# Input projection: x and weights multiplied as loaded, in plain fp32, in place of products of high and low fp32r parts

## The chip, the cores and the metric

The kernel runs on the 8 NeuronCores of one Trainium2 chip. Each core has its own TensorE (PE, with weight loads shown apart as PEld), VectorE (DVE), ScalarE (ACT), GpSimd (POOL) and SyncE (SP), and 16 DMA engines. The 8 cores share no data while they run. The metric is device time in microseconds (us) of the slowest core, the median of several runs.

## What is computed

One inference step of a one-layer decoder trunk for a prompt of 1024 positions and 8 sample sequences of 8. Each core takes one 128-position slice of the prompt, with all that came before it, and one sample sequence: 1032 columns. The part that changes is the first lines of a layer:

```python
xn = rmsnorm(x, norm_mix)
h = xn @ w_in
pa, pb, pc, pg = ...   # columns of h: branches A, B and C, and the gates
```

`w_in` has 1024 rows. 26 blocks of 128 of its columns feed the three branches (RWKV-7 mixing, stick-breaking attention, dilated attention); the other 24 blocks are gates, which a later stage multiplies. Everything is fp32.

## The kernel before

Stages run one after another with a barrier between them: `stage_project`, stick-breaking, dilated, `stage_delta` (the RWKV recurrence, and the gates' projection at its end), a short finish, `stage_dense`. Time is spent on one core as if it were alone.

**Projection.** `stage_project` goes through 26 tiles in the fixed list `order`; a tile is one block of 128 columns of `w_in`, times x over the columns that it needs (`span`, cut by `chunks`). Tiles 0 to 6, 8, 10, 12, 14, 24 and 25 are wide: three pieces of 344 or 346 columns, by 8 blocks of 128 contraction rows (k), 24 products. Tiles 20 and 22 have two pieces of 326 and 324, tiles 16 and 18 one of 266; tiles 7, 9 and 11 have one of 204, tile 13 one of 142, and tiles 15, 17, 19, 21 and 23 one of 138, with 8 products for each piece. That is 312 products of 344 or 346 columns, 48 of 266 to 326 and 72 of 138 to 204: 432.

**High and low parts.** A weight tile comes in two halves of 256 KB (`wt`, four rooms). ACT rounds each half to fp32r (`wh`, line 487), POOL subtracts (`wl`, line 173). ACT and DVE do the same with x (`xh`, line 523, `xl`, line 561). One product is three fp32r matmuls (lines 179 to 181): high weights by low x, high by high, low by high. A tile starts on PE when both of its halves are split (`pj_wh`, `pj_wl`).

**Around the tiles.** In tile 0, PE takes turns with the sums of squares for the norm (line 458, plain fp32, `ones` as weights): ACT squares odd k, POOL even k. The norm's factor is put in as DVE reads a tile out of PSUM (line 630, "evacuates" it). PSUM holds two tiles, so tile n waits until DVE has evacuated tile n-2 (`ev`). For the RWKV tiles ACT and DVE then mix neighbouring positions (lines 540 to 542 and 637). From tile 8 on, each of three pairs of heads is prepared in between: after tiles 8, 14 and 20, six plain fp32 matmuls (line 425) through two banks that ACT empties with sigmoids (497), upon which DVE makes a running sum (590 to 599); after tiles 9, 15 and 21, three more matmuls (438) through the same two banks, which DVE empties (603); then a chain on DVE with a reciprocal (611), exponentials from ACT (512 to 514) and six multiplications (615 to 624).

**Later use.** `xh` and `xl` of the core's own 138 columns go to DRAM (`g.xown`), and `stage_delta` loads them into `x2` for the gates, whose products stay split.

Of the kernel before, what the change touches and what calls it, by code (L numbers as in the profile page):

```python
# [229 lines left out]
def build(nc, a, outs):  # L230
    with ExitStack() as ctx:
# [15 lines left out]
        g.xown = [nc.dram_tensor(f"scr_{n}", (P, KT, W), F32, kind="Internal").ap() for n in ("xh", "xl")]  # L247
# [31 lines left out]
def stage_project(g):  # L279
# [44 lines left out]
    with ExitStack() as ctx:  # L324
        sb = lambda name, shape, dt=F32: ctx.enter_context(nc.sbuf_tensor(f"pj_{name}", shape, dt))
        xh, xl = sb("xh", [P, KT, TP]), sb("xl", [P, KT, TP])
        HK, ROOMS = KT // 2, 4
        wt = sb("wt", [P, ROOMS, HK, P])
        half = lambda t, m: t[:, m // 2 % 2, HK * (m % 2):HK * (m % 2 + 1)]
        wh, wl = sb("wh", [P, 2, KT, P]), sb("wl", [P, 2, KT, P])  # L330
# [13 lines left out]
        names = ("c", "p", "wa", "sh", "own", "z", "xh", "xl", "sq", "sqp", "sum", "mean", "root", "inv", "nl", "lt", "om",  # L344
                 "wh", "wl", "mm", "ev", "ma", "mix", "th", "use", "lx", "tk", "kk", "e1", "rt", "cut", "cu", "mids",
# [4 lines left out]
        with nc.Block() as block:  # L350
            @block.sync
            def _(eng):
# [17 lines left out]
                eng.wait_ge(s["xl"], KT + 1)  # L370
                for dst, src in zip(g.xown, (xh, xl)):
                    eng.dma_start(dst, src[:, :, W0:T]).then_inc(s["own"], 16)
# [11 lines left out]
                eng.wait_ge(s["own"], 32)  # L384

            @block.gpsimd
            def _(eng):
                def weights(m):
                    eng.wait_ge(s["wh"], m + 1)
                    low(eng, half(wl, m), wt[:, m % ROOMS], half(wh, m)).then_inc(s["wl"], 1)  # L390

# [3 lines left out]
                for k in range(0, KT, 2):  # L395
                    eng.wait_ge(s_x[k], 16)
                    if k >= 2:
                        eng.wait_ge(s["sum"], k - 1)
                    eng.tensor_tensor(sq(k), xs(k), xs(k), ALU.mult).then_inc(s["sqp"], 1)
                    if k == 0:  # L400
                        weights(0)
                        weights(1)
                for m in range(2, 2 * NTILE):
                    weights(m)

            @block.tensor
            def _(eng):
# [36 lines left out]
                for n, t in enumerate(order):  # L444
                    b = n % 2
                    eng.wait_ge(s["wl"], 2 * n + 2)
                    eng.wait_ge(s["wh"], 2 * n + 2)
                    if n >= 2:
                        eng.wait_ge(s["ev"], n - 1)
                    if n == 0:  # L450
                        eng.wait_ge(s["c"], 32)
                        for k in range(KT):
# [8 lines left out]
                            eng.wait_ge(s["xl"], k + 2)  # L461
                            for c, (c0, m) in enumerate(CHP):
                                mm = product(nc, g.ps[:, c, 0:m], (wh[:, b, k, :], wl[:, b, k, :]),
                                             (xh[:, k, c0:c0 + m], xl[:, k, c0:c0 + m]), k == 0, k == KT - 1)
                    else:
                        if n == 1:
                            eng.wait_ge(s["mean"], 1)
                        for c, (c0, m) in enumerate(chunks(t)):
                            for k in range(KT):
                                mm = product(nc, g.ps[:, 3 * b + c, 0:m], (wh[:, b, k, :], wl[:, b, k, :]),  # L470
                                             (xh[:, k, c0:c0 + m], xl[:, k, c0:c0 + m]), k == 0, k == KT - 1)
# [4 lines left out]
            def _(eng):  # L476
# [3 lines left out]

                def weights(n):
                    if n < NTILE:
                        if n >= 2:
                            eng.wait_ge(s["mm"], n - 1)
                        for m in (2 * n, 2 * n + 1):
                            eng.wait_ge(s_wt[m % ROOMS], 16 * (m // ROOMS + 1))
                            nc.scalar.copy(half(wh, m).bitcast(F32R), wt[:, m % ROOMS]).then_inc(s["wh"], 1)  # L487
# [1698 lines left out]
```

## Time and profile before

| | us |
|---|---|
| median of 3 runs | 1068.14 (1065.7 to 1069.18) |
| the profiled execution, slowest core | 1074.12 |
| its span, first to last instruction (core 5) | 1072.3 |
| spans of the other cores | 1027.8 to 1062.0 |
| PE busy in the span | 780.5 (73%) |
| DVE, ACT, POOL busy | 490.7, 350.6, 298.8 |

The profile is of core 5. The projection is the stretch from 0 to 303 us of its span. A row of a timeline gives start, duration, engine, line, operation, output<-inputs and shape; "x6" means six instructions merged; square brackets hold idle time just before and what ended it. Starts of consecutive matmuls, not their durations, tell what one costs, since a matmul's record runs on while the next has begun. The granted clock (PEclk) is TensorE's: 1.00 is 2.4 GHz, and 0.5, the only other level in the records, 1.2 GHz; a stretch with both has a mean between.

### The profile page before, as it was taken

To read this page: it belongs to the slowest core of one execution; us is meant where nothing else is said; L and a number is where in the kernel's file an instruction comes from. 1 tells how busy PE (TensorE), PEld (TensorE's weight loads), DVE (VectorE), ACT (ScalarE), POOL (GpSimd) and SP (SyncE) were. 2 spreads that over 40 slices of the span, in tenths; PEclk is the share of its full clock that TensorE was granted. 3 is DMA by queue.
4 is the path that set the end of the run, shared out by engine and by line. 5 is a ranking of instruction groups with operands and counts; after the bars stand their busy time and mean duration, and the time that the engine had idled before them with its cause. 6 is when DMAs were issued, how large, how long until landed. Compare 5 with 4: busy or idle time off the path is not lost. (4 is left out here: it accounts for less than half of the span.)

```text
span 1072.3 us, 22401 instructions; the slowest of 8 cores (1027.8 to 1072.3 us)
## 1 busy us (share of the span) xinstructions
PE 780.5 (73%) x9745; PEld 700.4 (65%) x9745; DVE 490.7 (46%) x961; ACT 350.6 (33%) x577; POOL 298.8 (28%) x325
## 2 busy tenths in 40 slices
PE   0999989868942279627858788879933877777696
PEld 0799969767941159214657678769923876666695
DVE  0452245373621140204434344344632767777765
ACT  1532243344224260203012112123531445555543
POOL 2322312242127100000010000006812246666662
PEclk9999979776975585766777677798965988888888
DMA  7112211121526200060040000005719345554461
GB/s 223 38 41 60 60 40 40 59 70 52 60 80 207 59 2 1 0 205 40 1 136 4 4 5 4 5 4 160 242 32 327 101 153 153 155 153 151 147 216 39
DMA packets 39049, 94.52 MB, mean 88 GB/s; under 512 B 4948, under 2 KB 15700, under 8 KB 38776
## 3 DMA queue, kind: packets, MB, share of 16 engines
q1 hardware_dynamic: 34488, 80.33, 24.8%
q0 software_dynamic: 2560, 8.39, 2.6%
q10 hardware_dynamic: 1904, 4.38, 1.7%
q8 instruction: 77, 1.26, 0.5%
q14 instruction: 20, 0.16, 0.1%
HBM read 90.41 MB, written 5.41 MB: 89 GB/s over the span
## 5 line engine op out<-in xcount | busy, mean ns | idle before, releaser
L179 PE MATMUL ps<-pj_xl,pj_wh 128*128 128x344 f32 (+7 forms) x432 | 145.3, 336 | 15.0 <-DVE cv L630 7.1
L180 PE MATMUL ps<-pj_xh,pj_wh 128*128 128x344 f32 (+7 forms) x432 | 140.8, 326 | 0.0
L181 PE MATMUL ps<-pj_xh,pj_wl 128*128 128x344 f32 (+7 forms) x432 | 140.5, 325 | 0.0
L193 PE MATMUL ps<-de_n,de_wh 128*128 128x276 f32 x352 | 105.4, 388 | 38.2 <-DVE de_wl L173 35.5
L173 POOL TENSOR_TENSOR de_wl<-de_wt,de_wh 128x1024 fp32r<-128x1024 f32 (+1 forms) x38 | 94.4, 2488 | 108.5 <-ACT de_wh L1930 108.5
L173 POOL TENSOR_TENSOR pj_wl<-pj_wt,pj_wh 128x512 fp32r<-128x512 f32 x52 | 70.2, 1370 | 175.3 <-ACT pj_wh L487 174.9
L193 PEld LDWEIGHTS ps<-de_n,de_wh 128*128 128x128 f32 x352 | 78.6, 223 | 42.2 <-issue 40.3
L179 PEld LDWEIGHTS ps<-pj_xl,pj_wh 128*128 128x128 f32 x432 | 88.0, 204 | 20.9 <-issue 13.7
L180 PEld LDWEIGHTS ps<-pj_xh,pj_wh 128*128 128x128 f32 x432 | 87.9, 204 | 1.6 <-issue 0.9
L173 DVE TENSOR_TENSOR de_wl<-de_wt,de_wh 128x1024 fp32r<-128x1024 f32 (+1 forms) x38 | 57.0, 1499 | 68.5 <-ACT de_wh L1930 68.4
L181 PEld LDWEIGHTS ps<-pj_xh,pj_wl 128*128 128x128 f32 x432 | 87.9, 204 | 0.0
L194 PE MATMUL ps<-de_n,de_wl 128*128 128x138 f32 x352 | 87.7, 249 | 0.0
L194 PEld LDWEIGHTS ps<-de_n,de_wl 128*128 128x128 f32 x352 | 79.6, 226 | 0.0
L1930 ACT CAST de_wh<-de_wt 128x1024 fp32r<-128x1024 f32 (+1 forms) x76 | 73.9, 1017 | 15.9 <-DMA de_wt<-in_w_out 15.9
L487 ACT CAST pj_wh<-pj_wt 128x512 fp32r<-128x512 f32 x52 | 29.5, 615 | 107.7 <-PE ps L181 107.7
L193 PE MATMUL ps<-de_a,de_wh 128*128 128x276 f32 x176 | 46.9, 358 | 6.1 <-POOL de_a L173 3.1
L193 PE MATMUL ps<-dl_x,dl_gh 128*128 128x276 f32 x192 | 49.1, 349 | 1.9 <-POOL dl_gl L173 1.3
L1359 POOL COPY dl_ti<-cf 128x192 f32<-128x192 f32 (+1 forms) x9 | 3.4, 378 | 149.5 <-DVE dl_uf L1688 149.5
L173 POOL TENSOR_TENSOR dl_gl<-dl_gt,dl_gh 128x1024 fp32r<-128x1024 f32 x12 | 32.7, 2730 | 43.3 <-ACT dl_gh L185 43.3
L194 PE MATMUL ps<-dl_x,dl_gl 128*128 128x138 f32 x192 | 44.4, 231 | 0.0
L1403 PE MATMUL ps<-dl_tz,dl_ti 32*32 32x32 f32 x1836 | 33.2, 217 | 15.4 <-issue 14.0
L709 POOL DMA_INDIRECT sb_pages<-in_pool,sb_rows x32 | 31.9, 998 | 41.3 <-DVE sb_rows L790 32.9
(351 smaller groups left out, 1703.4 us busy)
## 6 DMA issues: line engine op xcount, KB each, us to landing
de_wt<-in_w_up SPq DMA_DIRECT2D x44, 512.0 KB, 4.3
pj_wt<-in_w_in SPq DMA_DIRECT2D x52, 256.0 KB, 2.8
dl_gt<-in_w_in SPq DMA_DIRECT2D x24, 512.0 KB, 4.7
de_wt<-in_w_down SPq DMA_DIRECT2D x16, 512.0 KB, 4.5
de_wt<-in_w_out SPq DMA_DIRECT2D x8, 512.0 KB, 11.0
de_wb<-in_wbr SPq DMA_DIRECT2D x4, 768.0 KB, 15.5
de_wt<-in_w_down SPq DMA_DIRECT2D x8, 384.0 KB, 3.4
out_w<-in_win SPq DMA_DIRECT2D x1, 2040.0 KB, 21.7
```

The lines of the kernel that those rows point to most:

```text
L173: return eng.tensor_tensor(dst.bitcast(F32R), x, xh, ALU.subtract)
L179: nc.tensor.matmul(out, wh, xl, start=start, stop=False)
L180: nc.tensor.matmul(out, wh, xh, start=False, stop=False)
L181: return nc.tensor.matmul(out, wl, xh, start=False, stop=stop)
L193: nc.tensor.matmul(out, w[0].bitcast(F32R), pair, start=start, stop=stop, skip_group_check=True)
L194: return nc.tensor.matmul(out[:, n:2 * n], w[1].bitcast(F32R), pair[:, 0:n], start=False, stop=stop, skip_group_check=True)
L487: nc.scalar.copy(half(wh, m).bitcast(F32R), wt[:, m % ROOMS]).then_inc(s["wh"], 1)
L709: eng.indirect_dma_start(g.pages[:, n, :], None, a["pool"], bass.IndirectOffsetOnAxis(ap=g.rows[:, n:n + 1], axis=0)).then_inc(g.s_pg[n // ...
L1359: eng.tensor_copy(small(ti[:, gi % 2], gi), ident).then_inc(s["ti"], 1)
L1403: mm = nc.tensor.matmul(g.ps[rows, bank(what, gi, l), block_of(c, p)], lhs, rhs, start=True, stop=True)
L1930: nc.scalar.copy(wh[:, c % NWH, 0:m].bitcast(F32R), wt[:, c % NWT, 0:m]).then_inc(s["wh"], 1)
```

## The change

The projection multiplies `xn` (x times the norm's weight, fp32, written by the same ACT instruction that made `xh`) by the weights as they land. One product is one plain fp32 matmul. ACT's and POOL's passes over the weights and DVE's `xl` are gone; a weight tile comes in one DMA of 512 KB, with four rooms for whole tiles, and its first matmul waits for that DMA alone. One array, `xn`, goes to DRAM for the gates; `stage_delta` loads it and ACT and DVE split it there.

```diff
@@ stage_project
-        xh, xl = sb("xh", [P, KT, TP]), sb("xl", [P, KT, TP])
+        xn = sb("xn", [P, KT, TP])
...
+                    if n >= ROOMS:
+                        eng.wait_ge(s["mm"], n - ROOMS + 1)
+                    eng.dma_start(wt[:, n % ROOMS], a["w_in"][t]).then_inc(s_wt[n % ROOMS], 16)
...
-                for m in range(2, 2 * NTILE):
-                    weights(m)
...
-                    eng.wait_ge(s["wl"], 2 * n + 2)
-                    eng.wait_ge(s["wh"], 2 * n + 2)
+                    eng.wait_ge(s_wt[n % ROOMS], 16 * (n // ROOMS + 1))
...
-                                mm = product(nc, g.ps[:, 3 * b + c, 0:m], (wh[:, b, k, :], wl[:, b, k, :]),
-                                             (xh[:, k, c0:c0 + m], xl[:, k, c0:c0 + m]), k == 0, k == KT - 1)
+                                mm = nc.tensor.matmul(g.ps[:, 3 * b + c, 0:m], wt[:, n % ROOMS, k, :], xn[:, k, c0:c0 + m],
+                                                      start=(k == 0), stop=(k == KT - 1))
...
-                    weights(n + 2)
@@ stage_delta, SP, ACT, DVE
-                for i, src in enumerate(g.xown):
-                    eng.dma_start(x2[:, :, i, :], src).then_inc(s["xo"], 16)
+                eng.dma_start(xg[:, :, :], g.xown).then_inc(s["xo"], 16)
...
+                eng.wait_ge(s["xo"], 16)
+                high_scalar(nc, x2[:, :, 0, :], xg[:, :, :]).then_inc(s["xh"], 1)
                 for m in range(len(BATCHES) + 1):
...
                 link(V_.memset(st[:, :, :], 0.0))
+                eng.wait_ge(s["xh"], 1)
+                low(V_, x2[:, :, 1, :], xg[:, :, :], x2[:, :, 0, :]).then_inc(s["xl"], 1)
```

PE in tile 0, one step of k, before: the sums of squares, then the first of three products ("x2" and "x3" are equal rows in sequence).

```order
L458 MATMUL ps<-room,cf 128x344 [waits pj_sq]
L458 MATMUL ps<-room,cf 128x344 x2
L179 MATMUL ps<-pj_xl,pj_wh 128x344 [waits pj_xl,pj_xh]
L180 MATMUL ps<-pj_xh,pj_wh 128x344
L181 MATMUL ps<-pj_xh,pj_wl 128x344
```

The same step of the changed kernel:

```order
L443 MATMUL ps<-room,cf 128x344 [waits pj_sq]
L443 MATMUL ps<-room,cf 128x344 x2
L447 MATMUL ps<-pj_xn,pj_wt 128x344 [waits pj_xh]
L447 MATMUL ps<-pj_xn,pj_wt 128x344
L447 MATMUL ps<-pj_xn,pj_wt 128x346
```

Three matmuls for a piece have become one, of the kind that the sums already are, and the wait for the low part of x is gone.

ACT ahead of the sigmoids of the first pair (after tile 8), before:

```order
L540 ACTIVATE ar<-cv,par 128x192 [waits pj_ev]
L541 ACTIVATE ar<-cv,par 128x1
L542 ACTIVATE ar<-cv,par 128x7
L487 CAST pj_wh<-pj_wt 128x512 [waits pj_w0,pj_mm]
L487 CAST pj_wh<-pj_wt 128x512 [waits pj_w1]
L497 ACT_TABLE_LOAD
L497 ACTIVATE room<-ps,par 128x344 [waits pj_use] x3
```

There in the changed kernel:

```order
L512 ACTIVATE ar<-cv,par 128x192 [waits pj_ev]
L513 ACTIVATE ar<-cv,par 128x1
L514 ACTIVATE ar<-cv,par 128x7
L472 ACT_TABLE_LOAD
L472 ACTIVATE room<-ps,par 128x344 [waits pj_use] x3
```

The two casts of weights stood between and waited for tile 8's last matmul (`pj_mm`); now nothing that waits stands ahead of the table load. For the second and third pair it is different, in the changed kernel too; there the load itself waits for the first of the six matmuls (`pj_use`):

```order
L513 ACTIVATE alg<-cv,par 128x1
L514 ACTIVATE alg<-cv,par 128x7
L472 ACT_TABLE_LOAD [waits pj_use]
L472 ACTIVATE room<-ps,par 128x344 [waits pj_k2]
L472 ACTIVATE room<-ps,par 128x344 [waits pj_use] x2
```

DVE at the start of `stage_delta`, before:

```order
L1598 MEMSET dl_lo 128x768
L1598 MEMSET dl_ak 128x1536
L1599 MEMSET dl_st 128x192
L1603 TENSOR_TENSOR dl_ss<-dl_ss,amid 128x192
L1612 COPY_PREDICATED dl_ti<-dl_lev,ps 128x96 x2
```

And of the changed kernel:

```order
L1565 MEMSET dl_lo 128x768
L1565 MEMSET dl_ak 128x1536
L1566 MEMSET dl_st 128x192
L173 TENSOR_TENSOR dl_x<-dl_xg,dl_x 128x8x138
L1572 TENSOR_TENSOR dl_ss<-dl_ss,amid 128x192
L1581 COPY_PREDICATED dl_ti<-dl_lev,ps 128x96 x2
```

The subtraction for the gates' x now stands ahead of the recurrence's first steps, and it waits for ACT, whose rounding of `dl_xg` has become ACT's first instruction of the stage and waits for the load.

## Rows read from the trace of the kernel before

**Rows 1.** Stretches: us; PE, PEld, DVE, ACT, POOL busy (instructions); PEclk; DMA.

```profile
55.30:138.60 83.30, 82.65 (x529) 82.27 (x529) 27.48 (x32) 23.54 (x43) 20.93 (x16) 1.00 0.17 51
138.60:156.80 18.20, 13.48 (x44) 9.31 (x43) 10.25 (x31) 11.88 (x18) 4.97 (x4) 0.68 0.16 49
156.80:204.80 48.00, 43.79 (x268) 43.06 (x266) 21.15 (x21) 10.80 (x19) 11.71 (x8) 0.91 0.15 48
204.80:219.80 15.00, 13.06 (x43) 9.10 (x43) 8.64 (x30) 11.14 (x15) 4.57 (x4) 0.67 0.11 36
219.80:252.20 32.40, 22.86 (x148) 21.94 (x146) 19.37 (x16) 8.98 (x13) 12.96 (x9) 0.78 0.27 81
252.20:266.80 14.60, 12.66 (x43) 8.88 (x43) 8.17 (x29) 11.14 (x15) 4.55 (x4) 0.69 0.12 37
266.80:301.20 34.40, 34.02 (x220) 33.30 (x218) 17.61 (x18) 6.91 (x9) 5.46 (x5) 0.98 0.42 49
...
448.90:460.30 11.40, 11.40 (x54) 5.83 (x53) 0.00 (x0) 0.00 (x0) 0.00 (x0) 1.00 0.00 0
```

**Rows 2.** Timeline of PE in tile 0: one step of k, from sums to sums.

```profile
35.96 1.90 PE L458 MATMUL ps<-room,cf 128*128 128x344 f32 x6
...
37.85 0.32 PE L180 MATMUL ps<-pj_xh,pj_wh 128*128 128x344 f32 x1
...
39.11 0.45 PE L458 MATMUL ps<-room,cf 128*128 128x344 f32 x1
```

**Rows 3.** Timeline of PE in tile 17 (138 columns), five products apart.

```profile
223.54 0.28 PE L179 MATMUL ps<-pj_xl,pj_wh 128*128 128x138 f32 x1
...
225.21 0.27 PE L179 MATMUL ps<-pj_xl,pj_wh 128*128 128x138 f32 x1
```

**Rows 4.** Timeline at the start of the kernel: ACT, POOL, PE.

```profile
22.16 1.28 ACT L519 ACT_TABLE_LOAD   x1 [22.16 <-DMA pj_sh<-in_sh]
...
24.25 2.49 POOL L173 TENSOR_TENSOR pj_wl<-pj_wt,pj_wh 128x512 fp32r<-128x512 f32 x2 [8.35 <-ACT pj_wh L487]
...
26.80 3.81 PE L458 MATMUL ps<-room,cf 128*128 128x344 f32 x6 [26.80 <-POOL pj_wl L173]
```

**Rows 5.** Timeline after tile 8: PE, ACT and DVE in the first pair's preparation.

```profile
138.58 1.42 PE L425 MATMUL ps<-avt,oabc 64*128 64x344 f32 x4
138.69 1.14 ACT L487 CAST pj_wh<-pj_wt 128x512 fp32r<-128x512 f32 x2 [9.33 <-PE ps L181]
...
139.84 1.28 ACT L497 ACT_TABLE_LOAD   x1
...
141.14 0.99 ACT L497 ACTIVATE room<-ps,par 128x344 f32<-128x344 f32 x2
...
143.86 3.09 DVE L590 TENSOR_TENSOR_SCAN room<-cf,room 128x64 f32<-128x64 f32 x17 [3.75 <-ACT room L497]
```

**Rows 6.** Timeline of DVE: the multiplications of the second and of the third pair.

```profile
234.13 1.23 DVE L617 TENSOR_TENSOR ak<-ak,room 128x1032 f32<-128x1032 f32 x1 [2.05 <-ACT room L512]
...
242.20 0.42 DVE L630 TENSOR_TENSOR cv<-ps,inv 128x266 f32<-128x266 f32 x1
...
286.13 1.24 DVE L617 TENSOR_TENSOR ak<-ak,room 128x1032 f32<-128x1032 f32 x1 [2.06 <-ACT room L512]
...
291.24 1.35 DVE L630 TENSOR_TENSOR ck<-ps,inv 128x344 f32<-128x344 f32 x3
```

**Rows 7.** Timeline at the start of the delta stage: SP's queue and DVE.

```profile
540.24 1.79 SPq L1336 DMA_DIRECT2D dl_x<-scr_xh  x1
...
543.49 0.70 DVE L1598 MEMSET dl_lo<- 128x768 f32 x1 [6.06 <-DMA dl_lev<-in_c_level]
...
546.04 0.36 DVE L1603 TENSOR_TENSOR dl_ss<-dl_ss,amid 128x192 f32<-128x192 f32 x1
```

**Rows 8.** The page: one DMA issue and ACT's rounding, KB, us to landing; mean ns.

```profile
L1930 ACT CAST de_wh<-de_wt 128x1024 fp32r<-128x1024 f32 (+1 forms) x76 | 73.9, 1017 | 15.9 <-DMA de_wt<-in_w_out 15.9
...
dl_gt<-in_w_in SPq DMA_DIRECT2D x24, 512.0 KB, 4.7
```

More of the change, by code:

```diff
@@ L246, in build @@
         g.stored = nc.alloc_semaphore("stored")
-        g.xown = [nc.dram_tensor(f"scr_{n}", (P, KT, W), F32, kind="Internal").ap() for n in ("xh", "xl")]
+        g.xown = nc.dram_tensor("scr_xn", (P, KT, W), F32, kind="Internal").ap()
         with tensor("oabc", [P, 6, W]) as br, tensor("room", [P, 4, T]) as g.room:
@@ L325, in stage_project @@
         sb = lambda name, shape, dt=F32: ctx.enter_context(nc.sbuf_tensor(f"pj_{name}", shape, dt))
-        xh, xl = sb("xh", [P, KT, TP]), sb("xl", [P, KT, TP])
[L327 to L330, printed above, removed]
+        xn = sb("xn", [P, KT, TP])
+        ROOMS = 4
+        wt = sb("wt", [P, ROOMS, KT, P])
         raw = g.cv[:, 0:1 + TP]
@@ L343, in stage_project @@
         sq = lambda k: tmp[:, 2 + k % 2, 0:T]
-        names = ("c", "p", "wa", "sh", "own", "z", "xh", "xl", "sq", "sqp", "sum", "mean", "root", "inv", "nl", "lt", "om",
-                 "wh", "wl", "mm", "ev", "ma", "mix", "th", "use", "lx", "tk", "kk", "e1", "rt", "cut", "cu", "mids",
+        names = ("c", "p", "wa", "sh", "own", "z", "xh", "sq", "sqp", "sum", "mean", "root", "inv", "nl", "lt", "om",
+                 "mm", "ev", "ma", "mix", "th", "use", "lx", "tk", "kk", "e1", "rt", "cut", "cu", "mids",
                  "ex", "k2", "rk", "end", "chain", "achain")
@@ L369, in _ @@
                 eng.wait_ge(s["xh"], KT + 1)
-                eng.wait_ge(s["xl"], KT + 1)
-                for dst, src in zip(g.xown, (xh, xl)):
-                    eng.dma_start(dst, src[:, :, W0:T]).then_inc(s["own"], 16)
+                eng.dma_start(g.xown, xn[:, :, W0:T]).then_inc(s["own"], 16)
                 eng.wait_ge(s["lt"], 1)
@@ L383, in _ @@
                 eng.wait_ge(s["p"], 64)
-                eng.wait_ge(s["own"], 32)
+                eng.wait_ge(s["own"], 16)
             @block.gpsimd
             def _(eng):
-                def weights(m):
-                    eng.wait_ge(s["wh"], m + 1)
-                    low(eng, half(wl, m), wt[:, m % ROOMS], half(wh, m)).then_inc(s["wl"], 1)
                 for t in (g.k, g.v, g.avt):
@@ L460, in _ @@
                             eng.wait_ge(s["xh"], k + 2)
-                            eng.wait_ge(s["xl"], k + 2)
                             for c, (c0, m) in enumerate(CHP):
-                                mm = product(nc, g.ps[:, c, 0:m], (wh[:, b, k, :], wl[:, b, k, :]),
-                                             (xh[:, k, c0:c0 + m], xl[:, k, c0:c0 + m]), k == 0, k == KT - 1)
+                                mm = nc.tensor.matmul(g.ps[:, c, 0:m], wt[:, n % ROOMS, k, :], xn[:, k, c0:c0 + m], start=(k == 0), stop=(k == KT - 1))
                     else:
@@ L479, in _ @@
                     eng.dma_start(xs(k), a["xT"][:, k, :]).then_inc(s_x[k], 16)
[L481 to L487, printed above, removed]
                 def prepare(p, k):
@@ L518, in _ @@
                 eng.wait_ge(s["sh"], 16)
[L519 to L520 removed]
+                nc.scalar.copy(xn[:, :, T:TP], sh[:, :, :]).then_inc(s["xh"], 1)
                 for k in range(KT):
                     eng.wait_ge(s_x[k], 16)
[L523 removed]
+                    nc.scalar.activation(xn[:, k, 0:T], xs(k), ACT.Copy, scale=g.col("norm_mix", k)).then_inc(s["xh"], 1)
                     nc.scalar.activation(last[:, k, :], xs(k)[:, SEQ - 1:T:NQ], ACT.Copy, scale=g.col("norm_mix", k)).then_inc(s["nl"], 1)
```

26 lines of the change are left out of this document (4 added, 22 removed).

## The prediction

> **What bounds the kernel now.** I read the windows first, cut at the places where the work changes [rows 1]. The projection, the first 303 us, is PE's: from 55.3 to 138.6 PE is busy 82.65 of 83.30 us at 2.4 GHz, from 266.8 to 301.2 34.02 of 34.40. The three preparations of a pair of heads lie between: 138.6 to 156.8, 204.8 to 219.8 and 252.2 to 266.8, 18.2, 15.0 and 14.6 us long. There matmuls, sigmoids and DVE's chain take turns, and PE's clock is on average 0.67 to 0.69, mostly 1.2 GHz. In the stretch 219.8 to 252.2 PE has 9.5 us of idle time, since DVE is late with evacuations. A barrier ends the stage, and the next ones hold no instruction that changes until the delta stage, so what the projection gains or loses should arrive at the end in full.
>
> **Price of a product.** Tile 0 has both kinds of matmul side by side [rows 2]. One step of k, from one group of sums to the next, lasts 39.11 - 35.96 = 3.15 us. It holds six records of the sums, plain fp32, and nine fp32r matmuls. From the second of the nine (37.85) to the next sums (39.11) are eight starts: 1.26 / 8 = 0.1575 us each. So the six records take 3.15 - 9 x 0.1575 = 1.73, or 0.289 each. The program has three matmuls there where the profile counts six records: one plain fp32 matmul is two passes over the array, each at about half the rate. One product of 344 columns thus costs 3 x 0.1575 = 0.4725 now and will cost 2 x 0.289 = 0.578, **+0.105 us, 22% more**. The other stretch of nothing but plain fp32, 448.9 to 460.3, agrees: 54 passes of 256 columns in 11.40 us, 0.211 each, and at a clock of 1.00 throughout [rows 1].
>
> Narrow products are another matter. Five products of 138 columns lie (225.21 - 223.54) / 15 = 0.111 us apart per matmul [rows 3], where 138/344 of 0.1575 would be 0.063: something else than columns, probably the loading of new weights, sets 0.111. A plain pass of 138 columns, by 0.289 / 344 a column, is 0.116, so the product falls from 0.333 to 0.232, -0.1, or -0.8 for a tile of eight. At 204 columns the columns alone would be 0.093 of 0.1575, so the same 0.111 holds, and the two are equal (0.343 against 0.333), at 266 the loss is some 0.06 (+0.5 a tile), and at 324 to 326 about 0.09 (+1.4 for the 16 products of a tile). The break-even is thus near 200 columns, and 360 of 432 products are at or above it.
>
> **The change part by part,** in order of time, against the profiled execution.
>
> Start: PE begins at 26.80, on POOL's second subtraction [rows 4]. Its first matmuls then need only the weights, the square of x and, for the products, ACT's `xn`. ACT's table load starts at 22.16 on the DMA of `sh`, so PE can begin between that and 24.25, where POOL's subtraction began; I take 23.0, -3.8. Tile 0 has 24 products: +2.5. Together **-1.3**.
>
> 55.3 to 138.6: seven wide tiles, 168 products, x 0.105 = +17.6, less the 0.65 of idle time that waited for split weights: **+17.0**.
>
> First preparation: ACT's two casts (1.14) and a table load (1.28) stand between tile 8's last matmul and the first sigmoid at 141.14 [rows 5]. The order of the changed kernel lets ACT load the table while tile 8 runs, so sigmoids can begin when the first bank is filled, after about 0.7: -1.9 surely. DVE's scan then starts as much earlier. What remains must hold DVE's work, 8.64 and 8.17 in the two later blocks [rows 1], behind 0.7 for the first matmuls and 0.99 for two sigmoids; PE's work at 2.4 GHz would be 13.06 x 0.67 = 8.8 and runs beside it. With 1.4 for hand-overs and the last matmuls I get 1.7 + 8.6 + 1.4 = 11.7 us, provided the clock stays at 2.4 GHz. Before, PE fell to half while it waited here. The first block goes from 18.2 to 11.7: **-6.5** (bounds -1.9 and -8). In the second and third the table load itself still waits for a matmul, so just the casts (1.14) go surely: 15.0 and 14.6 to 11.7, **-3.3 and -2.9** (bounds -1.1 and -4.5 each). What hides the rest of ACT's and POOL's splitting, in the long stretches, is PE; there its end brings nothing.
>
> 156.8 to 204.8: three wide tiles at +2.5 and narrow ones around -0.8 stand against 4.2 us of idle time and a clock of 0.91 in this stretch, which the fewer waits should partly give back: **-0.5** (bounds -1.3, +3).
>
> 219.8 to 252.2: here DVE is the bound. The multiplications of the second pair, from 234.13 to the next evacuation, take 8.07 us; the third pair's, with the same instructions, 5.11 [rows 6]. POOL's subtractions of weights run beside the former alone, so without them -3.0. The Trainium skill, "SBUF — State Buffer", section Who interferes with whom, has an exclusive lock between a DVE instruction with two SBUF inputs and a GpSimd one that reads SBUF; the two rows agree with it, and other DVE work beside POOL's subtractions would gain as well. Tiles 16 and 20 cost +0.5 and +1.4. Sum **-1.1**.
>
> 266.8 to 301.2: tile 22 +1.4, tile 23 -0.8, the wide tiles 24 and 25 +5.0, a wait for split weights -0.4: **+5.2**.
>
> Sum: -1.3 + 17.0 - 6.5 - 0.5 - 3.3 - 1.1 - 2.9 + 5.2 = +6.6. For a fall of the clock in stretches where PE still waits I add 1, between 0 and 7: **+7.6** for the projection, range +3 to +13.
>
> Delta stage: DVE's subtraction of the gates' x now stands ahead of `dl_ss` (546.04) [rows 7]. It waits for ACT's rounding, which waits for the load of `xg`. The load is issued at 540.24; a DMA of the same 512 KB size class took 4.7 us to landing [rows 8], so about 545. ACT's rounding of 1104 elements a partition costs about 1.1, by 1017 ns for 1024 [rows 8]; DVE's subtraction 1.25, by 1.23 for 1032 [rows 6]. So DVE is through at about 547.4 to 547.8, **+1.8** (bounds +1, where the load lands early and only DVE's own 1.25 counts, and +5, where it lands late or ACT's first work is late too). What queues behind is DVE's whole recurrence, a chain, so I let it count in full. The smaller stores and loads (one array of `xn` for two) are hidden.
>
> Total +9.4: 1074.1 + 9.4 = 1083.5 for a run like the profiled one. The median of the runs is 6 below it, and the same difference gives 1068.1 + 9.4 = **1077.5**.
>
> **The rivals.**
>
> *The blocks give nothing back.* If PE's clock stays at half in the preparations and their waits are set by DVE and the matmuls alone, the three blocks give only the certain 1.9 + 1.1 + 1.1 and no more: +8.6 on top, and with the clock's fall in neighbouring tiles up to +12: about **1088**. For it: all three are at 0.67 to 0.69 now, and the matmuls at 1.2 GHz last twice as long. Against it: each fall came where PE waited on ACT or DVE, and these waits get shorter.
>
> *The clock holds.* With fewer waits PE might keep 2.4 GHz through 156.8 to 252.2. Two stretches at 0.91 and 0.78 would give back up to 6 us more: **1071**, at the edge of no change.
>
> *A plain product is one halved pass* (the other side). If the two records were two instructions of the profile's counting and not two passes in time, a product would cost 0.289 in place of 0.4725: 360 products x -0.184 = -66, with the narrow ones -75 in all: **993**. Decisive is the start-to-start time: six records of the sums take 1.73 us in rows 2, and 54 records 11.40 in rows 1, for 27 matmuls. That leaves it little. The Trainium skill, "Perfetto Trace Analysis", section Engine Utilization, has the array's output rate halved for FP32_LOW_HIGH; read for the whole product it would give this time, but the trace shows the halving for each of two passes.
>
> *Plain fp32 lowers the clock in the wide tiles.* Every product then doubles: 168 x 0.578 = +97 in the first long stretch alone, over **1180**. Against it: 54 plain passes at 1.00 in a row, and tile 0's mix.
>
> **How the numbers follow.** My forecast has a chance of 0.66, the blocks that give nothing back 0.17, the clock that holds 0.11, the single pass 0.03, half clock 0.03. What can be measured here is about 0.3%, 3.2 us: 1064.9 to 1071.3. Within my forecast the range +3 to +13 of the projection and +1 to +5 of the delta stage makes 1072 to 1086; with the first two rivals the range is **1069 to 1090**. Faster needs the single pass or twice the saving that I count: 0.06. Same: most of the clock that holds: 0.10. Slower 0.84.
>
> **What will show it.** Plain passes of 344 columns 0.289 apart in the wide tiles, and the stretch of tiles 1 to 7 100 us long at 1.00; 138-column tiles shorter by 0.8; PE's first matmul near 23; the blocks after tiles 8, 14 and 20 near 11.7 us at a clock above 0.8; no POOL beside DVE's multiplications, and 5.1 us for both pairs; the end of the projection at about 310; `dl_ss` 1.8 us later from the stage's start. I am wrong if the blocks stay as long as they are, if narrow plain products do not get cheaper, or if weights at 2 x 0.289 starve for their DMA: a wide tile takes 13.9 us, a load about 5, so with four rooms I see no reason.

## The result and the profile after

| | before | changed |
|---|---|---|
| median, us | 1068.14 (1065.0 to 1071.1) | 1074.9 (1072.1 to 1082.2) |
| ratio to before, 95% interval | | 1.0074 (1.0054 to 1.0095) |
| the profiled execution, us | 1074.12 | 1070.6 |
| end of the projection, mean of 8 cores | 301.2 | 312.5 |
| delta stage, mean of 8 cores | 247.8 | 246.6 |

The kernel became 0.7% slower, 7.9 us by the ratio; 9.4 were forecast. The two profiled executions, taken alone, say the opposite: 1070.6 against 1074.12. The stick-breaking stage, which the change does not touch, lasted 153.9 us on core 5 before and 144.4 after, from its first instruction to that of the next stage. Stages are therefore compared one by one, and over all cores. The projection's end is that of ACT's last instruction in it.

The windows of the changed kernel (core 5; us; PE, PEld, DVE, ACT, POOL busy; PEclk; DMA), cut at the same places as [rows 1]:

```profile
54.80:155.10 100.30, 100.30 (x354) 66.14 (x353) 26.07 (x32) 16.15 (x28) 0.00 (x0) 1.00 0.14 42
...
155.10:167.70 12.60, 9.68 (x35) 6.04 (x35) 9.08 (x31) 8.64 (x13) 0.00 (x0) 0.93 0.30 85
167.70:216.00 48.30, 47.76 (x180) 32.44 (x178) 19.10 (x21) 6.25 (x11) 0.00 (x0) 0.98 0.16 44
216.00:229.00 13.00, 11.37 (x36) 7.42 (x36) 8.78 (x30) 8.88 (x11) 0.00 (x0) 0.74 0.21 58
229.00:260.80 31.80, 24.76 (x100) 18.93 (x98) 16.29 (x15) 4.63 (x5) 0.00 (x0) 0.84 0.25 76
260.80:273.70 12.90, 11.27 (x36) 7.45 (x36) 8.31 (x29) 8.87 (x11) 0.00 (x0) 0.74 0.19 46
273.70:312.50 38.80, 38.77 (x147) 26.09 (x145) 17.47 (x17) 4.63 (x5) 0.00 (x0) 1.00 0.17 28
```

The seven wide tiles went from 83.3 to 100.3 us, with PE busy throughout at full clock. The three preparations, 18.2, 15.0 and 14.6 us before, are 12.6, 13.0 and 12.9, and their clock is 0.93 and 0.74 in place of 0.67 to 0.69. POOL does nothing. The products take more of PE's time, and the waits beside them have become shorter.

PE at the start (the rows that answer to [rows 2] and the last of [rows 4]):

```profile
24.38 3.81 PE L443 MATMUL ps<-room,cf 128*128 128x344 f32 x6 [24.38 <-DMA pj_wt<-in_w_in]
...
30.44 1.90 PE L443 MATMUL ps<-room,cf 128*128 128x344 f32 x6
32.18 1.91 PE L447 MATMUL ps<-pj_xn,pj_wt 128*128 128x344 f32 x6
33.92 1.90 PE L443 MATMUL ps<-room,cf 128*128 128x344 f32 x6
```

Sums and products now have the same rhythm: six passes in 1.74 us, 0.290 each. PE starts on the first weights' DMA, at 24.38 on this core and at 22.8 on average.

The second preparation (PE, ACT, DVE):

```profile
215.98 1.42 PE L411 MATMUL ps<-avt,oabc 64*128 64x344 f32 x4
...
216.90 1.28 ACT L472 ACT_TABLE_LOAD   x1 [14.09 <-PE ps L411]
218.20 0.99 ACT L472 ACTIVATE room<-ps,par 128x344 f32<-128x344 f32 x2
218.80 1.28 PE L411 MATMUL ps<-avt,oabc 64*128 64x344 f32 x4 [1.40 <-ACT room L472]
...
220.26 3.09 DVE L556 TENSOR_TENSOR_SCAN room<-cf,room 128x64 f32<-128x64 f32 x17 [2.75 <-ACT room L472]
...
222.62 4.05 PE L453 MATMUL ps<-pj_xn,pj_wt 128*128 128x138 f32 x16
```

The casts are gone, but the table load still stands between the first matmul and the first sigmoid, PE waits 1.40 us for it, and the clock then falls: 16 passes of 138 columns take 4.05 us, where 0.117 each at full clock would be 1.9.

In the first preparation the table load is out of the way, and another wait has become the last one:

```profile
165.37 0.43 DVE L603 SCALAR_TENSOR_TENSOR ar<-cv,pj_omu,ar 128x200 f32<-128x200 f32 x1 [0.90 <-ACT ar L514]
165.83 0.94 DVE L569 TENSOR_SCALAR room<-ps 128x344 f32<-128x344 f32 x2
166.40 1.51 PE L424 MATMUL ps<-room,cf 128*128 128x344 f32 x2 [2.79 <-DVE room L569]
```

DVE reads the two banks out (L569) only after it has mixed the next tile (L603), for which it waited on ACT.

The multiplications of the second pair, and the start of the delta stage (DVE, ACT; both on core 5):

```profile
243.43 1.23 DVE L583 TENSOR_TENSOR ak<-ak,room 128x1032 f32<-128x1032 f32 x1 [2.05 <-ACT room L487]
...
248.54 0.43 DVE L596 TENSOR_TENSOR cv<-ps,inv 128x266 f32<-128x266 f32 x1
...
542.53 0.70 DVE L1565 MEMSET dl_lo<- 128x768 f32 x1 [5.02 <-DMA dl_lev<-in_c_level]
...
544.95 1.12 ACT L185 CAST dl_x<-dl_xg 128x1104 fp32r<-128x1104 f32 x1 [6.76 <-DMA dl_xg<-scr_xn]
...
546.18 1.31 DVE L173 TENSOR_TENSOR dl_x<-dl_xg,dl_x 128x1104 fp32r<-128x1104 f32 x1 [1.14 <-ACT dl_x L185]
...
547.41 0.35 DVE L1572 TENSOR_TENSOR dl_ss<-dl_ss,amid 128x192 f32<-128x192 f32 x1
```

The multiplications take 5.11 us, as the third pair's did before [rows 6]. `dl_ss` starts 8.27 us into the stage, which begins at 539.14; before it was 7.14, from 538.90 to 546.04 [rows 7]. DVE's first instruction of the stage, which waits for the load of `dl_lev`, comes 3.39 us into it, before 4.59 [rows 7].

### The profile page after: what moved, and what is told of

It reads as the page before. It is cut to its first block and busy times, and to the rows that moved or that the text cites. A ratio compares the mean times of both kernels' runs of the same rounds, so it can differ in the third digit from the quotient of the medians.

```text
span 1068.7 us, 21365 instructions; the slowest of 8 cores (1033.9 to 1068.7 us)
## 1 busy us (share of the span) xinstructions
PE 798.4 (75%) x9313; PEld 650.4 (61%) x9313; DVE 469.9 (44%) x953; ACT 323.4 (30%) x526; POOL 228.4 (21%) x273
## 5 line engine op out<-in xcount | busy, mean ns | idle before, releaser
L453 PE MATMUL ps<-pj_xn,pj_wt 128*128 128x344 f32 (+7 forms) x816 | 222.7, 435 | 7.6 <-DVE cv L596 4.1
L453 PEld LDWEIGHTS ps<-pj_xn,pj_wt 128*128 128x128 f32 x816 | 153.9, 200 | 77.3 <-issue 14.3
L193 PE MATMUL ps<-de_n,de_wh 128*128 128x276 f32 x352 | 108.0, 394 | 35.5 <-DVE de_wl L173 32.8
L1899 ACT CAST de_wh<-de_wt 128x1024 fp32r<-128x1024 f32 (+1 forms) x76 | 74.0, 1018 | 17.5 <-DMA de_wt<-in_w_out 17.5
L193 PE MATMUL ps<-de_a,de_wh 128*128 128x276 f32 x176 | 48.2, 365 | 6.3 <-DVE de_wl L173 3.5
L1368 PE MATMUL ps<-dl_tu,dl_lo 32*32 32x32 f32 x1836 | 30.7, 209 | 18.3 <-issue 16.6
L596 DVE TENSOR_TENSOR cv<-ps,inv 128x344 f32<-128x344 f32 (+6 forms) x31 | 13.6, 485 | 69.5 <-PE ps L453 69.5
L1368 PE MATMUL ps<-dl_tz,dl_ti 32*32 32x32 f32 x1836 | 31.6, 214 | 16.1 <-issue 15.4
L194 PE MATMUL ps<-de_a,de_wl 128*128 128x138 f32 x176 | 42.0, 239 | 0.0
L1544 ACT COPY dl_tz<-ps 128x192 f32<-128x192 f32 (+3 forms) x54 | 16.6, 308 | 81.9 <-PE ps L1368 81.3
L193 PEld LDWEIGHTS ps<-de_a,de_wh 128*128 128x128 f32 x176 | 36.2, 206 | 7.4 <-DVE de_wl L173 2.6
L1917 ACT ACTIVATE de_cv<-de_u,par,cw 128x138 f32<-128x138 f32 x44 | 19.8, 498 | 67.9 <-DVE de_u L2043 67.9
L1368 PEld LDWEIGHTS ps<-dl_tu,dl_lo 32*32 32x32 f32 x1836 | 26.0, 120 | 21.8 <-issue 17.9
## 6 DMA issues: line engine op xcount, KB each, us to landing
out_w<-in_win SPq DMA_DIRECT2D x1, 2040.0 KB, 26.4
```

The costliest lines, as they stand in the source:

```text
L193: nc.tensor.matmul(out, w[0].bitcast(F32R), pair, start=start, stop=stop, skip_group_check=True)
L194: return nc.tensor.matmul(out[:, n:2 * n], w[1].bitcast(F32R), pair[:, 0:n], start=False, stop=stop, skip_group_check=True)
L453: mm = nc.tensor.matmul(g.ps[:, 3 * b + c, 0:m], wt[:, n % ROOMS, k, :], xn[:, k, c0:c0 + m], start=(k == 0), stop=(k == KT - 1))
L596: ins = V_.tensor_tensor(dst, g.ps[:, 3 * (n % 2) + c, 0:m], g.inv[:, c0:c0 + m], ALU.mult)
L1368: mm = nc.tensor.matmul(g.ps[rows, bank(what, gi, l), block_of(c, p)], lhs, rhs, start=True, stop=True)
L1544: ins = nc.scalar.copy(tz[rows, gi % 2, 0:cells(gi) * BLOCK], g.ps[rows, bank("z", gi, l), 0:cells(gi) * BLOCK])
```

## The experiments

Lengths by stretch, from the starts of PE's instructions, are means over the 8 cores, in us. In some profiles some cores have a third granted clock in the projection, 0.81; they are left out of the table (two cores of e10, with 4.7 us of it, are kept). The same code differs from profile to profile: the changed projection ends at 312.5, in e5 at 312.8 (six cores), and in e9 and e9b, which only add to its end, ACT is through at 311.5 and 310.1. A difference below some 2.5 us in this column says little by itself; single stretches of these four profiles agree within 1 us. "1" to "3" are the preparations, "1 to 2" and "2 to 3" what lies between them.

| kernel | PE's start | tiles 0 to 8 | 1 | 1 to 2 | 2 | 2 to 3 | 3 | rest | projection |
|---|---|---|---|---|---|---|---|---|---|
| before | 25.6 | 111.2 | 17.5 | 48.0 | 15.1 | 32.4 | 14.7 | 36.5 | 301.2 |
| changed | 22.8 | 130.8 | 12.5 | 48.2 | 12.8 | 31.7 | 12.8 | 40.9 | 312.5 |
| e1 fp32r, no split (4 cores) | 25.4 | 111.0 | 11.9 | 45.8 | 14.1 | 30.0 | 13.9 | 36.4 | 288.4 |
| e2 plain, with splits | 25.6 | 131.1 | 17.1 | 49.6 | 13.6 | 34.4 | 13.6 | 42.4 | 327.5 |
| e3 (2 cores) | 22.1 | 130.4 | 12.3 | 47.9 | 10.5 | 31.5 | 10.6 | 41.0 | 306.3 |
| e7 | 22.1 | 130.4 | 12.3 | 48.2 | 10.5 | 29.9 | 10.7 | 41.2 | 305.4 |
| e8 | 25.6 | 111.4 | 14.2 | 48.5 | 12.7 | 32.2 | 12.7 | 37.3 | 294.6 |
| e10 | 22.2 | 130.6 | 14.1 | 49.2 | 11.8 | 33.9 | 12.9 | 40.9 | 315.7 |
| e11 | 23.6 | 110.3 | 16.2 | 44.5 | 15.2 | 29.6 | 14.7 | 35.8 | 289.9 |

**e1 and e2: the other two corners of the square.** Products and splitting can be changed apart.

```diff
# e1, against the changed kernel (wr: one weight tile, rounded once)
-  mm = nc.tensor.matmul(g.ps[...], wt[:, n % ROOMS, k, :], xn[:, k, c0:c0 + m], ...)
+  mm = product(nc, g.ps[...], (wr[:, k, :], wr[:, k, :]), (xn[:, k, c0:c0 + m], xn[:, k, c0:c0 + m]), ...)
# e2, against the kernel before
-  mm = product(nc, g.ps[...], (wh[:, b, k, :], wl[:, b, k, :]), (xh[...], xl[...]), ...)
+  mm = nc.tensor.matmul(g.ps[...], wh[:, b, k, :], xh[:, k, c0:c0 + m], ...)
```

> The changed kernel, but each product is again three fp32r matmuls, and nothing is split: all of them read one weight tile that ACT rounds once at the start, and xn rounded. (Left out: the low parts, and all weight tiles but the first; the loads and the waits for them stay.) It separates what the removal of the splitting gives from what the longer products cost. My ledger has the two independent of each other: products cost +2.5 in tile 0, +17.6 in the seven wide tiles, 4 to 7 between the first two preparations and +5.6 at the end, some 31 us of the changed kernel's projection (309 to 315 us on the 8 cores). Without them the projection is about 282 us and the time 1075 - 31 + 1 (the one cast at the start) = 1045 us. Rival: the shorter waits are there only because longer products cover DVE and ACT; then waits come back with the shorter products, the projection is 292 or longer and the time 1055 or more.

> The kernel before with all its splitting, its loads and its waits, but each product is one plain fp32 matmul of the high parts. (Left out: what the low parts add.) The other corner of the square. My ledger: the products alone cost +2.5 +17.6 +3 to 7 +0 to 2.4 +5.6, some 31 us, and the preparations stay at 18.2, 15.0 and 14.6 us within 1, because ACT's casts still stand ahead of the sigmoids: 1068 + 31 = 1099 us. Rival: plain fp32 itself keeps PE's clock up and so shortens the preparations, whatever ACT does; they would be near 13 us here too and the time about 1089.

Measured: e1 1053.5 us, ratio 0.990 (0.984 to 0.996); e2 1089.7, 1.021 (1.014 to 1.027). For e1 1045 had been expected, and 1055 or more by its rival; its projection of 288.4 lies between 282 and 292. Longer products cost 327.5 - 301.2 = 26.3 us of the projection with the splitting and 312.5 - 288.4 = 24.1 without; the end of the splitting gives 12.8 with fp32r and 15.0 with plain products. e1's one cast costs more than the 1 us counted: PE starts at 25.4 there and not at 22.8. Without these 2.6 us the pairs are 26.3 and 26.7, and 15.4 and 15.0. The two are nearly independent, as the ledger had them, but both were sized too large: 31 for the products in place of 24 to 27, and so some 20 for the splitting in place of 13 to 15. The table shows where: the wide tiles ahead of the first preparation cost 19.8, as counted, but between the first two preparations only 1.6 to 2.4 where 4 to 7 were counted. PE had idle time there before [rows 1], which fits; no run took it apart. In e2 the first preparation stays at 17.1 on average, 15.4 to 19.0 on single cores, with ACT's cast and table load again ahead of the sigmoids (core 5):

```profile
157.59 1.42 PE L425 MATMUL ps<-avt,oabc 64*128 64x344 f32 x4
157.70 1.14 ACT L486 CAST pj_wh<-pj_wt 128x512 fp32r<-128x512 f32 x2 [11.85 <-PE ps L469]
...
158.86 1.28 ACT L496 ACT_TABLE_LOAD   x1
...
160.75 1.95 PE L425 MATMUL ps<-avt,oabc 64*128 64x344 f32 x4 [1.74 <-ACT room L496]
```

So plain fp32 by itself does not shorten this one; its rival's time came out by the smaller size of the products, not by its reason. The other two fell by 1.5 and 1.1 with plain products, and without the splitting too they are longer with fp32r, 14.1 and 13.9 (e1) against 12.8. The second and third hold a tile of 138 columns, whose plain products are cheaper; the first holds one of 204, where both kinds cost the same. That fits, and was not tested apart.

**e3 and e7: table loads ahead of the waits.**

```diff
                         if p:
+                            nc.scalar.activation(spare[:, p:p + 1], g.col("rwkv_w0", p), ACT.Sigmoid)
                             eng.wait_ge(s["k2"], 2 * p)
...
                     elif k == 3:
+                        nc.scalar.activation(spare[:, PAIRS + p:PAIRS + p + 1], g.col("rwkv_w0", p), ACT.Exp)   # e7 alone
                         eng.wait_ge(s["cu"], p + 1)
```

> The changed kernel plus one sigmoid of a single column ahead of ACT's wait in the second and third preparation, so that the table load no longer waits for the first matmul. I forecast 11.7 us for each preparation, and the last two are 13.0 and 12.9. If the 1.28 us of table load behind the first matmul, and the fall of PE's clock right after the 1.40 us that PE then waits, are what I missed, both come down to 11.5 and the time falls by 3 us, to 1072. Rival: the DVE chain sets the length of the blocks, not when the sigmoids begin; they stay within 0.4 and the time at 1075.

> The changed kernel with two instructions of one column on ACT for each pair: a sigmoid ahead of ACT's wait in the second and third preparation, which took both from 12.8 to 10.5 us in the earlier run, and now also an exponential ahead of ACT's wait for DVE's running sum, so that the second table load no longer stands between DVE and its multiplications (DVE waits 2.05 us there now). If DVE's chain is what bounds the stretch between the second and third preparation, it falls by 1.2 from 31.7 and the projection by 6 in all, to 306; time 1069, no slower than the kernel before. Rival: the exponential's load was hidden, the stretch stays, the projection is 308.

In e3 the load is done long before the second preparation (core 0, ACT and PE), nothing of 1.28 us stands between matmul and sigmoid, and PE's second group follows the first without a wait:

```profile
201.38 1.28 ACT L468 ACT_TABLE_LOAD   x1
...
214.54 4.44 PE L412 MATMUL ps<-avt,oabc 64*128 64x344 f32 x12
215.48 1.06 ACT L474 ACTIVATE room<-ps,par 128x344 f32<-128x344 f32 x2 [12.60 <-PE ps L412]
...
218.91 2.15 PE L454 MATMUL ps<-pj_xn,pj_wt 128*128 128x138 f32 x16
```

Both preparations come to 10.5, 1 us less than expected: 16 narrow passes take 2.15 us in place of 4.05, as the clock did not fall: the granted clock is 1.00 over these passes, and 0.50 over those of the changed kernel. One table load of 1.28 us behind the first matmul cost 2.3. The time of e3, 1074.8 with a ratio of 1.007 (1.004 to 1.010; 1072 expected), does not show it; six of its cores had the clock of 0.81, and a projection of up to 324 us. e7, without that, shows it: the stretch from 2 to 3 falls from 31.7 to 29.9 besides, the projection to 305.4 (306 expected), the time is 1071.8 (1069 expected), ratio 1.0036 (0.9997 to 1.0076), no longer clear of the kernel before.

**e4, e5 and e6: the delta stage.** e5 is the changed kernel again, on the chip of e6 to e8.

```diff
# e4
+                for i in range(3):
+                    link(low(V_, x2[:, :, 1, :], xg[:, :, :], x2[:, :, 0, :]))
                 low(V_, x2[:, :, 1, :], xg[:, :, :], x2[:, :, 0, :]).then_inc(s["xl"], 1)
# e6: in the projection, ACT after tile 2, DVE after tile 3; stage_delta as in the kernel before
+                        high_scalar(nc, oh[:, :, :], xn[:, :, W0:T]).then_inc(s["oh"], 1)
+                        low(V_, ol[:, :, :], xn[:, :, W0:T], oh[:, :, :]).then_inc(s["ol"], 1)
```

> The changed kernel with DVE's subtraction of the gates' x at the start of the delta stage made four times in a row, about 3.9 us more ahead of the recurrence. My prediction counted whatever stands there in full: the stage, 240 to 250 us on the 8 cores, would be 3.9 us longer and the time 1079. The trace of the changed kernel speaks for the rival: its 1.1 us of delay has shrunk to 0.4 or less some 36 us into the stage, so something else than DVE's chain sets the pace there; then the delay at the 36 us mark is below 2 and the time within 1.5 of 1075.

> The changed kernel as it is, beside the next three on one chip. It should again be about 0.7% slower than before: a projection of 312 us, preparations of 12.5, 12.8 and 12.8 us. Every reading of the next three runs is made against this profile.

> The changed kernel, but the high and low parts of the gates' x are made by ACT and DVE in the projection, after tiles 2 and 3, where both have time, and the delta stage is again that of the kernel before: it loads both parts. My prediction charged the delta stage 1.8 us (1 to 5) for the subtraction ahead of the recurrence, and four subtractions in place of one have passed on all of their delay. Then the first steps of the recurrence come 1.5 to 2.5 us earlier than in the changed kernel, the stage is as much shorter, and the time 1073. Rival: the recurrence meets another limit by 40 us into its stage, as the first pair of profiles seemed to say (1.4 us later at the start, 0.7 earlier at 40 us), and neither stage nor time changes by more than 0.5.

Four subtractions in a row, and `dl_ss` behind them (e4, core 5, DVE; the stage begins at 521.3):

```profile
528.89 5.33 DVE L173 TENSOR_TENSOR dl_x<-dl_xg,dl_x 128x1104 fp32r<-128x1104 f32 x4 [0.95 <-ACT dl_x L185]
534.14 0.35 DVE L1574 TENSOR_TENSOR dl_ss<-dl_ss,amid 128x192 f32<-128x192 f32 x1
```

On the four cores of one die, DVE's first step of the recurrence comes 3.3 us later than in e3 on the same chip, 4.3 later 40 us in, and the stage is 254.5 long against 248.4, 6.1 more where 3.9 were expected. The delay passes through; the rival falls. The time, 1085.6 (ratio 1.014, 1.009 to 1.019), holds more than that, as the clock of 0.81 was there too. e6 is the other direction: the first step 2.7 us earlier than in e5, 1.2 to 1.9 earlier from 40 to 164 us in, the time 1073.8 (ratio 1.0064, 1.003 to 1.010). The stage, 245.8 against 248.7 in e5 and 246.6 in the first profile of the changed kernel, is 1 to 3 us shorter. e5 itself was timed at 1079.3; its projection is 312.8 on the cores without a clock of 0.81. Single profiles of one code spread by up to 4 us here, but all of them sort the same way: the stage as in the kernel before, with one matmul a product (e2, e6), lasts 245.9 in both; the changed stage with one (changed, e3, e5, e7, e9b, e10) 245.7 to 249.8, on average 247.8; the stage as before with three matmuls (before, e8, e11) 247.1 to 249.1, on average 248.0. So the subtraction costs nearly 2 us, as forecast, and yet the stage had not become longer. Something else gave as much back.

**e9 and e9b: how far down PE's program the stage lies.**

```diff
+                for i in range(217):      # 108 in e9b
+                    nc.tensor.matmul(g.ps[:, 7, 0:1], g.ident, g.ones[:, 0:1], start=True, stop=True)
```

> The changed kernel with 217 plain fp32 matmuls of one column added at the end of PE's part of the projection, so that PE's program has as many matmuls ahead of the delta stage as the kernel before. Their own time (some 50 us) means nothing. In the profiles so far the stretch of the delta stage from DVE's third to its fifth step (13 to 40 us in) is 26.4, 26.6 and 26.8 us in the three kernels with three matmuls a product, and 24.6 to 25.5 in all with one. If that is where PE's instructions lie, which it waits for there up to 1.7 us at a time, the stretch goes to 26.5 here. Rival: it has another cause; 24.8.

> The same with half as many, 108. By the first theory the stretch from 13 to 40 us of the delta stage differs from both 24.8 and 26.5 or lies at one of them, and PE's waits for instructions fall at other matmuls; by the rival it is 24.8 again.

The stretch from DVE's third to its fifth step is on average 26.4, 26.6, 26.7 and 26.3 us in the four kernels with three matmuls a product (before, e1, e8, e11) and 24.7 to 25.5 in the eight with one. With 217 matmuls of padding it is 26.0, with 108 25.1. e1 has the changed delta stage and e2 the old one, and both follow the products and not the stage. Core by core, the stretch takes 26 us or more on 5 of 8 cores before, on 2 in the changed kernel, on 6 with 217 matmuls of padding and on 3 with 108; most others are near 24.5. A second quantity moves with it: DVE's first instruction of the stage, which waits for the load of `dl_lev`, comes 4.5 to 4.6 us after the stage's start in the four kernels with three matmuls, at 4.4 with 217 matmuls of padding, and at 3.0 to 3.5 in the nine others. PE waits four times in this stretch for nothing that the profile shows; in the changed kernel (core 5):

```profile
560.16 0.61 PE L1368 MATMUL ps<-dl_tz,dl_ti 32*32 32x32 f32 x47 [1.68 <-issue]
...
563.64 1.08 PE L1368 MATMUL ps<-dl_tz,dl_ti 32*32 32x32 f32 x65 [1.68 <-issue]
```

and with 217 matmuls of padding:

```profile
641.40 0.54 PE L1371 MATMUL ps<-dl_tu,dl_lo 32*32 32x32 f32 x24 [0.84 <-issue]
...
644.80 0.79 PE L1371 MATMUL ps<-dl_tu,dl_lo 32*32 32x32 f32 x41 [0.74 <-issue]
```

They come at other matmuls and have other lengths. On this core the stretch is 24.4 us in the changed kernel and 24.2 with the padding, so these rows show that the waits move, and not what lengthens the stretch on other cores. That its mean goes with the count of PE's matmuls ahead is seen in all profiles, and the padding, in one profile each, moves it by 1.2 us with 217 and by 0.3 with 108; by what way, whether by these waits, the clock or the later load, stays open.

**e10 and e11: POOL's subtractions alone.**

```diff
# e10, against the changed kernel: after each tile, into a buffer that nobody reads
+                        low(eng, wd[:, h], w, w).then_inc(s["wl"], 1)
# e11, against the kernel before: POOL's loops over weights() removed, and
-                    eng.wait_ge(s["wl"], 2 * n + 2)
-  mm = product(nc, g.ps[...], (wh[:, b, k, :], wl[:, b, k, :]), ...)
+  mm = product(nc, g.ps[...], (wh[:, b, k, :], wh[:, b, k, :]), ...)
```

> The changed kernel, with POOL subtracting two halves of a weight tile after each tile as it did before, into a buffer that nobody reads and nobody waits for. In e8 DVE's subtractions of 0.22 and 1.24 us took 1.32 and 2.25 beside POOL's. If POOL's subtractions, by holding up DVE, are a good part of what the splitting cost (15.0 us of the projection with plain products), the stretch between the second and third preparation goes from 31.7 to 34, the preparations gain 1 to 1.5 us each, the projection is near 317 and the time 1080. Rival: the casts of ACT and the waits alone cost it; nothing moves by more than 1 us and the time is that of the changed kernel, 1075.

> The kernel before without POOL's subtractions: ACT's casts, their waits and three fp32r matmuls a product stay, the low weights are replaced by the high ones. (Left out: the low parts of the weights.) The complement: if POOL's hold on DVE counts, the stretch after the second preparation goes from 32.4 to 30, the one before it from 48.0 to 46.5, the start comes 1.5 earlier, the first preparation stays above 16 because of ACT's casts; the projection 294 and the time 1061. Rival: only the start and the 0.65 of wait in the wide tiles are gained, the projection is 299 or more.

e10's multiplications (core 0, DVE and POOL) against the rows of the changed kernel above:

```profile
244.11 3.43 POOL L173 TENSOR_TENSOR pj_wd<-pj_wt 128x512 fp32r<-128x512 f32 x2 [4.25 <-PE ps L464]
244.57 2.07 DVE L595 TENSOR_TENSOR avt<-avt,room 128x1032 f32<-128x1032 f32 x1
246.68 1.95 DVE L597 TENSOR_TENSOR avt<-avt 128x1032 f32<-128x1032 f32 x1
```

Instructions of 1.23 us take 2.07 and 1.95 beside POOL, and POOL's two, 1.03 each where they run alone, 3.43. No engine that computes waits for these subtractions (only the loads of later weights do, before they overwrite a tile), and still the first preparation grows by 1.6 and the stretch from 2 to 3 by 2.2. The second preparation, which was to grow as well, shrinks by 1.0, and the third stays. The projection is 3.2 longer, against 5 expected; the time, 1086.3 with a ratio of 1.021 (1.013 to 1.029), is more than the projection explains, and the rest was not traced. e11 is plainer: without POOL's work the projection is 289.9, 11.3 shorter (7 expected), and the time 1054.0, ratio 0.990 (0.986 to 0.994). Its preparations keep 16.2, 15.2 and 14.7, since ACT's casts are still there; the gain lies at PE's start (2.0), from 1 to 2 (3.5) and from 2 to 3 (2.8). Of the 12.8 us that the whole splitting costs with fp32r products (15.4 without e1's late start), POOL's subtractions, DVE's slower work and the waits for them make up most.

**e8: the kernel before, with another order on ACT.**

```diff
                 for n, t in enumerate(order):
-                    weights(n + 2)
+                    if step(n)[1] not in (0, 1):
+                        weights(n + 2)
...
+                    if step(n)[1] == 1:
+                        weights(n + 2)
                     prepare(*step(n))
...
 # in prepare, k == 0, after the square of k (and the two instructions of e7):
+                        weights(FIRST + STEPS * p + 2)
```

> The kernel before, products and splitting unchanged, with another order on ACT: the casts of the weights come after the sigmoids and the first work on k in a preparation (and after the mixing of the next tile), and the table loads come early as in e7. If what the change gave back in the preparations was ACT's order, and not the end of the splitting as such or the longer products, this keeps nearly all of it without the 26 us of longer products: preparations near 12, 11.7 and 11.7 in place of 17.5, 15.1 and 14.7, the projection at 288, the time at 1055, faster than both. Rival: POOL's subtractions, which then start later, hold up the tile behind each preparation; the blocks stay within 1.5 us of before and the time above 1063.

Measured: 1062.3 us, ratio 0.9963 (0.992 to 1.0002), projection 294.6. It is the fastest complete kernel of the study, if just not clear of the one before by its interval; of the projection's expected gain of 13 us half came, of the time's, by the ratio, about a third. DVE and POOL of e8 (core 0) in the second preparation show the other half:

```profile
207.47 1.32 DVE L605 TENSOR_SCALAR room<-room,amid 128x8 f32<-128x8 f32 x1
208.82 2.25 DVE L606 TENSOR_TENSOR room<-room 128x1032 f32<-128x1032 f32 x1
...
207.50 4.71 POOL L173 TENSOR_TENSOR pj_wl<-pj_wt,pj_wh 128x512 fp32r<-128x512 f32 x3 [20.91 <-ACT pj_wh L488]
```

and the same two of the changed kernel, with POOL idle:

```profile
224.95 0.23 DVE L564 TENSOR_SCALAR room<-room,amid 128x8 f32<-128x8 f32 x1
225.21 1.24 DVE L565 TENSOR_TENSOR room<-room 128x1032 f32<-128x1032 f32 x1
```

The casts have left the way of the sigmoids, but POOL's subtractions, which follow them, now fall on DVE's chain and hold it up by 2.1 us. That is the rival's mechanism, at a smaller price: 12.7 us, where before had 15.1 and e3, without POOL, 10.5. How much of the 2.2 to e3 is POOL's stays open, as e3 also has the plain products, with which this preparation is 1.3 shorter (e1 against changed).

## Why the prediction was right, and where not

**The price of a product** was right: 0.289 to 0.290 a pass, and 100.3 us for the stretch of the seven wide tiles, +17.0 as counted. The narrow passes, 0.117, and the 324 to 326 columns, 0.272 to 0.274, came as forecast. By the prediction's own rates the loss is 0.08 a product at 266 columns and 0.10 at 324 to 326, where it wrote 0.06 and 0.09: half a microsecond in all. The rivals of a single pass and of a lower clock under plain fp32 fell with this row.

**The start** gave 2.4 on core 5, and 2.9 on average, and not 3.8: PE now waits for the whole tile's 512 KB, where ACT used to begin on the first half. With tile 0, -0.5 stands where -1.3 stood.

**The preparations** are the step that failed: 11.7 us for each, measured 12.6, 13.0 and 12.9 on core 5, so 9.3 us given back and not 12.7. The prediction had read from the order that the table load of the second and third still waits for a matmul, but priced that as if it were over with the casts. e3 put the price at 2.3 us each, 1.28 of it the load; the rest came with the clock that fell after PE's wait, which no run took apart. At 10.5 without the load, the sum of 11.7 had 1.2 too much elsewhere. In the first, the wait that came last was DVE's mixing of tile 9 ahead of the two banks, which the sum had not seen; no run took it away. "The blocks give nothing back" is refuted by 9.3 against its 4.1.

**Between the preparations** +0.3 and -0.6 on core 5 against -0.5 and -1.1, and the last stretch +4.4 against +5.2. POOL's hold on DVE, read from [rows 6], was right: 5.11 us for both pairs. The Trainium skill's page "SBUF — State Buffer", section Who interferes with whom, states that lock; e10 shows it with POOL's work made useless, and in e8 a DVE instruction of 8 columns too took 1.32 beside POOL in place of 0.23.

**The clock** was to cost 1 us more. The stretches that waited less kept more of it: 0.93, 0.98, 0.74, 0.84 and 0.74, where [rows 1] has 0.68, 0.91, 0.67, 0.78 and 0.69. That gain lies in the lengths above; the second and third preparation missed the 0.8 that was to show. The rival of a clock that holds does not stand: between the preparations the clock is 0.98 and 0.84, and these stretches give no 6 us more.

**The projection** came out at +11.3 where +7.6 stood, inside the range of +3 to +13. It does not arrive "in full": what lies between it and the next stage took 5.7 us before and takes 4.8, so that stage begins 10.5 later on average.

**The delta stage** was to cost 1.8 us. The subtraction does (e4, e6), but the stage's mean went from 247.8 to 246.6, and over all profiles it stays where it was. `dl_ss` starts 1.4 us later on average: the subtraction and its waits cost 2.7 (e6), and the earlier load of `dl_lev` gives 1.5 back. Between 13 and 40 us the stage then runs 1.6 us faster. Both go with the number of matmuls ahead (e9). "The next ones hold no instruction that changes" was true of the code and not of where it lies.

**The sum** was near by luck in part. The two errors, 3.7 too little in the projection and 2 to 3 too much here, nearly cancel, and the measured +7.9 stands closer to the forecast than its terms do. The terms as measured, 10.5 that arrive from the projection and -1.2, make +9.3, inside the interval of 5.8 to 10.1 around 7.9; profiles of one execution each can say no more.

## What to carry to other kernels

Price a change of number format twice: by the passes of the array (here 0.578 against 0.4725 us at 344 columns, and a floor of 0.11 us an fp32r matmul, so that narrow products gain and wide ones lose), and by what the format makes the other engines do, which here was worth 13 to 15 us although PE was the bound. Before an operation is removed because others wait for it, look at its order: another order on ACT, with the table loads early, gave 7.7 us in the three preparations (e8), where the whole change gave 9.2 and the end of the splitting by itself 7.4 (e1). Compare kernels by stage and over all cores, since a stage that nobody touched can differ by more than the change.

## What the runs showed that was not expected

- A table load that ScalarE has to make takes over the wait of the instruction behind it. One dummy instruction of one column ahead of the wait took a preparation from 12.8 to 10.5 us (e3).
- With 217 more matmuls ahead of a stage, a stretch of it was 1.2 us longer and a load at its start came 1.2 us later (e9, one profile), with no line of the stage altered.
- On some cores of some chips a dense stretch had a third granted clock. Two windows of wide tiles in e5, core 0:

```profile
67.00:81.90 14.90, 14.90 (x44) 9.40 (x43) 1.95 (x3) 1.52 (x3) 0.00 (x0) 0.81 0.11 35
85.00:99.90 14.90, 14.90 (x53) 9.76 (x52) 2.77 (x5) 2.37 (x6) 0.00 (x0) 1.00 0.16 50
```

PE was busy in both without a gap, and did 44 passes in place of 53. The Trainium skill, "TensorE: Matmul & The Clock Gate", section Seeing it yourself, tells of a 13/16 clock for a whole die once three of its cores run dense matmuls. These rows agree in the level, and not in the rest: of the die's four cores only 0 and 1 had it in this stretch, for 15.1 us, and in the changed kernel's profile all eight ran 100 us of wide tiles at 1.00. When it sets in was not tested.
